# Attention output from whole probabilities on the present values and one masked half on the difference of neighbouring values, whole copies on ScalarE

## The chip, the cores and the metric

The kernel is one program on one core of a Trainium2 chip. The metric is the device time of one execution in microseconds (us), taken as the median of three runs. A profile of one more execution gives the busy time, the waits and the order of every engine: PE is TensorE (matmuls; PEld are its weight loads), DVE is VectorE, ACT is ScalarE, POOL is GpSimd, SP is SyncE, which issues most DMAs.

## The reference, cut to what matters

One decoder layer on 2048 tokens of width 1024: a mixer of three head groups (sliding-window attention, retention, pooling), then a feed-forward sublayer. Only the attention's last product is touched:

```python
kk, vv = with_prev(kb), with_prev(vb)          # each 128-query block sees the block before it and its own
band = (dist >= 0) & (dist < WINDOW)           # dist = 128 + i - j, WINDOW = 128
scores = jnp.where(valid, scores, NEG_INF)
p = jnp.exp(scores - m[..., None])
denom = p.sum(axis=-1) + jnp.exp(sink - m)
o = jnp.einsum('bnihgd,bnjhd->bnihgd', p, vv)  # 6 query heads, 2 key-value heads, 64 wide
o = o / denom
```

A query at place i of its block sees the keys after place i of the block before and the keys up to place i of its own block. So at every place j exactly one of the two keys counts, and a block's probabilities fit into one 128x128 tile per head: where j > i it holds the weight of the earlier block's key, elsewhere that of the present one's.

## The kernel before, in words

The mixer runs in four passes of 512 tokens (q = 0 to 3), each with four blocks of 128 tokens (b = 0 to 3); the feed-forward part follows. Pass 0 is written differently (`direct_in(q)` is true for it alone); passes 1 to 3 are alike. Matmuls of the projections are made of three products of high and low halves (lines L2658, L2659, L2660), so every weight unit that arrives by DMA in one of three `stage` buffers is split by ACT (`split_hi`, L1102, `ring_hi`) and then by DVE (`split_lo`, L2004, `ring_lo`), which frees the stage buffer for the next load by SP.

There is no scheduler. Each engine has one list of instructions written out by hand (`act_rounds` and `dve_rounds`, then `mixer_act` and `mixer_dve`, and `mixer_pe`), carries them out in that order, and waits on semaphores. A pass's attention lies in eight rounds (i = 0 to 7), one for each piece of work: piece i is block i // 2 and key-value head i % 2, with its three query heads side by side in 384 columns. In round i PE does eleven steps of the projection of this pass (33 matmuls), with the block's scores between the sixth and the seventh, and then:

- `att_transposes(i)` (L2826) turns the piece's three probability tiles into a PSUM bank, T0 or T1 by turns. It waits until piece i - 2 has left that bank.
- `evac_pt(i)` on DVE (L1847) reads the bank twice and writes both halves of `pt`: times the first mask (j > i) into columns 0 to 383, times the second (j <= i) into columns 384 to 767. These are the parts for the earlier and the present block.
- `att_out(b)` on PE (L2842), after six steps of rounds 2, 4 and 6 for blocks 0, 1 and 2, and after the pass's next projection for block 3, waits for pieces 2b and 2b + 1 and accumulates the first half of `pt` times the values of block b - 1 (`vtok[:, b]`) and the second times those of block b (`vtok[:, b + 1]`).

In between, DVE adds up and inverts the denominators (`softmax`, L1831 and L1833, with `rsum`, `ses` and `rinv`), ACT scales the next piece's tiles by them (`normalize`, L1137) and takes exponentials (`exps`, L1233 and L1236), and both carry projection tiles from PSUM to `zt`: `w_out` (L1129) and `evac_G` (L1225) on ACT, `w_add` (L2048) on DVE. POOL does the products of a rotation (`rot_b`, L990, two instructions for a block, from `zt` and the tables `tabs`); it starts those of blocks 0, 1 and 2 when `w_add(8)`, `w_add(9)` and DVE's own rotation step (L1861, L1866) are done. After round 7 ACT splits the units 26 and 27, takes a last tile of the projection, splits 28 and 29, takes two tangents (L1269), `yA_high(3)` (L1245) and the transposed queries and keys of the retention (`evac_qkT`, L1258), for which PE waits at `ret_scores(0)` (L2870).

The words that matter of the code, without the views of shapes:

```python
for half in range(2):                                                   # evac_pt
    dve.tensor_tensor(pt[:, k, 384 * half:384 * half + 384], (T0, T1)[k][:, 0:384], window[:, half:half + 1, :], ALU.mult)
pe.wait_ge(pt_evac.sem, pt_evac.now(q, 4 * b + 3))                      # att_out
pe.matmul(att_bank(q, b)[a:a + HEAD, 0:384], vtok[:, b + half, a:a + HEAD], pt[:, g, 384 * half:384 * half + 384], ...)
```

Of the kernel before, what the change touches and what calls it, by code (L numbers as in the profile page):

```python
# [7 lines left out]
P = 128  # L8
D = 1024
SEQ = 2048  # L10
HEAD = 64
# [13 lines left out]
NQ = SEQ // QT  # L25
NB = QT // P
# [53 lines left out]
def direct_in(q):  # L80

    return q == 0
# [65 lines left out]
def build(nc, x, xt, wmix, wup, wdn, cst, tab, onehot, gmix, gmlp, gfin, sinks, rel_bias, pool_w, pool_scale, wquad, out):  # L148
# [6 lines left out]
    with ExitStack() as ctx:  # L155
# [3 lines left out]
        def work(name, offset, shape, dt=F32):  # L159
            return at(name, KEEP + offset, shape, dt)  # L160
# [4 lines left out]
        def sem(name):  # L165
            return ctx.enter_context(nc.semaphore(name))
# [65 lines left out]
        stage = work("stage", 188416, [P, STAGE, 1024])  # L232
        xq = work("xq", 200704, [P, NB, D])

        zt_r = work("zt_r", 46208, [P, NB, 4 * 3 * P], F32R)
        rt_f = work("rt_f", 179200, [P, 12 * P])
        rt_r = work("rt_r", 179200, [P, 12 * P], F32R)
# [98 lines left out]
        x2_evac = Events(sem("x2_evac"), NT - T_OA)  # L336

        carried = Events(sem("carried"), (4, 3, 3, 3))
        wact_done = Events(sem("wact_done"), (0, 16, 16, 16))
        wdve_done = Events(sem("wdve_done"), (0, 26, 26, 26))  # L340
        vtr_done = Events(sem("vtr_done"), 1)
        v_evac = Events(sem("v_evac"), 4)
        s_done = Events(sem("s_done"), 8)
        sc_done = Events(sem("sc_done"), 16)
        rowmax_done = Events(sem("rowmax_done"), 16)
# [3 lines left out]
        norm_done = Events(sem("norm_done"), 16)  # L349
        pn_done = Events(sem("pn_done"), 24)  # L350
        ptr_done = Events(sem("ptr_done"), 8)
        pt_evac = Events(sem("pt_evac"), 16)
        o_done = Events(sem("o_done"), 4)
        yAhi_done = Events(sem("yAhi_done"), 4)
        yAlo_done = Events(sem("yAlo_done"), 4)
# [190 lines left out]
            else:  # L546
                eng.wait_ge(tile_done.sem, tile_done.now(q, T_UP1 if d == 18 else T_OR - 1 if d < 22 else NT - 1))

        A_SEQ = [("A21", c) for c in range(4)] + [("hi", c) for c in (0, 1, 3, 2)] + [("out", k) for k in (0, 1, 4, 5, 6, 7, 12, 13)]
        V_SEQ_W = ([(n, c) for n in ("S3", "S1", "S2", "S4") for c in range(4)]  # L550
                   + [("lo", c) for c in (0, 1, 3, 2)] + [("out", k) for k in (2, 3, 8, 9, 10, 11)])

        def wact(q, name, i):
            return wact_done.now(q, A_SEQ.index((name, i)))

# [22 lines left out]

        def s_hi_whole(j):
            return s_hi[:, j, :].rearrange("p (a t) -> p a t", a=2) if j in (1, 3) else s_hi[:, j, :]  # L580

        def quadrants_at(c):
            return (tsum_odd[:, :, :], tsum[:, 0, :]) if c == 3 else (tsum[:, :, :], tsum_d[:, :])

        def att_bank(q, b):
            return OB if direct_in(q) or b == 3 else T1
# [54 lines left out]
        def _(sp):  # L641
# [117 lines left out]
            mixer_loads(NQ - 1, True)  # L759

            evacuated(sp, NQ - 1, T_UP1)
            sp.wait_ge(pt_evac.sem, pt_evac.now(NQ - 1, 15))
            sp.dma_start(grow[:, :], gmlp.to_broadcast([P, D])).then_inc(gain2_full, 16)

            def load_h(p, i):
# [325 lines left out]
        def _(act):  # L1091
# [110 lines left out]
            def evac_T(q, t):  # L1202
# [6 lines left out]
                    dst = vT[:, :]  # L1209
                act.activation(dst, dense[t % 3][:, :], ACT.Copy).then_inc(z_evac.sem, 1)  # L1210

            def evac_v(q):

                act.wait_ge(vtr_done.sem, vtr_done.now(q, 0))
                act.wait_ge(carried.sem, carried.now(q, 1))
                for b in range(NB):
                    act.wait_ge(rstd_done.sem, rstd_done.now(q, b))
                    act.activation(vtok[:, b + 1, :], T0[:, b * P:(b + 1) * P], ACT.Copy, scale=rstd[:, b:b + 1]).then_inc(v_evac.sem, 1)
# [223 lines left out]
            def act_rounds(q):  # L1442

                w_out(q, 0)
                normalize(q, 0)
                w_out(q, 1)
                exps(q, 1)
                split_hi(q, 12)
                split_hi(q, 13)

                normalize(q, 1)
                split_hi(q, 14)
                split_hi(q, 15)
                exps(q, 2)
                w_out(q, 4)

                normalize(q, 2)
                w_out(q, 5)
                split_hi(q, 16)
                w_out(q, 6)  # L1460
                yA_high(q, 0)
                split_hi(q, 17)
                exps(q, 3)
                w_out(q, 7)

                normalize(q, 3)
                split_hi(q, 18)
                split_hi(q, 19)
                exps(q, 4)

                normalize(q, 4)
                split_hi(q, 20)
                split_hi(q, 21)
                yA_high(q, 1)
                split_hi(q, 22)
                exps(q, 5)
                w_out(q, 12)
                split_hi(q, 23)

                w_out(q, 13)  # L1480
                normalize(q, 5)
                exps(q, 6)
                split_hi(q, 24)
                split_hi(q, 25)
                evac_G(q, 8)

                normalize(q, 6)
                evac_G(q, 9)
                yA_high(q, 2)
                exps(q, 7)  # L1490
                tanh_of(q, 0)

                normalize(q, 7)
                evac_G(q, 10)
                tanh_of(q, 1)
                split_hi(q, 26)
                split_hi(q, 27)
                evac_G(q, 11)
# [267 lines left out]
        def _(dve):  # L1766
# [74 lines left out]
            def evac_pt(q, i):  # L1841
                k = i % 2
                dve.wait_ge(ptr_done.sem, ptr_done.now(q, i))
                if i >= 2:
                    dve.wait_ge(o_done.sem, o_done.now(q, i // 2 - 1))
                for half in range(2):
                    dve.tensor_tensor(pt[:, k, 384 * half:384 * half + 384].rearrange("p (h m) -> p h m", h=3),  # L1847
                                      (T0, T1)[k][:, 0:384].rearrange("p (h m) -> p h m", h=3),
                                      window[:, half:half + 1, :].to_broadcast([P, 3, P]), ALU.mult).then_inc(pt_evac.sem, 1)

            def yA_low(q, b):
                dve.wait_ge(yAhi_done.sem, yAhi_done.now(q, b))
# [275 lines left out]
            def dve_rounds(q):  # L2128
# [36 lines left out]
                split_lo(q, 14)  # L2165
                split_lo(q, 15)

                evac_pt(q, 1)
                softmax(q, 2)
                split_lo(q, 16)  # L2170
# [472 lines left out]
        def _(pe):  # L2643
# [169 lines left out]
            def att_transposes(q, i):  # L2813
                k = i % 2
                pe.wait_ge(pn_done.sem, pn_done.now(q, 3 * i + 2))
                if i == 0:
                    pe.wait_ge(v_evac.sem, v_evac.now(q, 3))
                elif i == 1:
                    pe.wait_ge(s_poolact, 6)
                    pe.wait_ge(rb_done.sem, rb_done.now(q, 0))  # L2820
                else:
                    pe.wait_ge(pt_evac.sem, pt_evac.now(q, 2 * i - 3))
                    if i % 2 and not direct_in(q):
                        pe.wait_ge(yAlo_done.sem, yAlo_done.now(q, (i - 3) // 2))
                for h in range(3):
                    last = pe.transpose((T0, T1)[k][:, h * P:(h + 1) * P], score_buf(i // 2)[:, k, 256 * h:256 * h + P], ident[:, :])  # L2826
                last.then_inc(ptr_done.sem, 1)

            def att_out(q, b):
                pe.wait_ge(pt_evac.sem, pt_evac.now(q, 4 * b + 3))  # L2830
                if b == 3 and not direct_in(q):
                    pe.wait_ge(wdve_done.sem, wdve(q, "out", 9))
                if b:
                    pe.wait_ge(yAlo_done.sem, yAlo_done.now(q, b - 1))
                else:
                    pe.wait_ge(ret_read.sem, ret_read.before(q, 7))
                    pe.wait_ge(ret_read.sem, ret_read.before(q, 6))
                    pe.wait_ge(v_evac.sem, v_evac.now(q, 3))
                for half in range(2):
                    for g in range(2):  # L2840
                        a = HEAD * g
                        last = pe.matmul(att_bank(q, b)[a:a + HEAD, 0:384], vtok[:, b + half, a:a + HEAD], pt[:, g, 384 * half:384 * half + 384],  # L2842
                                         start=(half == 0), stop=(half == 1))
                last.then_inc(o_done.sem, 1)

            def qk_transposes(q, b):
                pe.wait_ge(rot_done.sem, rot_done.now(q, 2 * b + 1))
                if b == 0:
                    pe.wait_ge(pt_evac.sem, pt_evac.now(q, 15))
                else:  # L2850
                    pe.wait_ge(qkT_evac.sem, qkT_evac.now(q, 2 * b - 1))
                if b >= 2:
                    pe.wait_ge(yRlo_done.sem, yRlo_done.now(q, b - 2))
                for k in range(2):
                    for c in range(3):
                        last = pe.transpose((T0, T1)[k][:, c * P:(c + 1) * P], zt[:, b, 384 * k + c * P:384 * k + (c + 1) * P], ident[:, :])  # L2856
                    last.then_inc(qktr_done.sem, 1)
# [406 lines left out]
```

## Time and profile before

| | |
|---|---|
| median of three runs | 1995.75 us (1995.33 to 1996.48) |
| the profiled execution's own time | 1996.79 us |
| its span, first to last instruction | 1995.0 us |
| mean granted TensorE clock | 0.999 |
| PE busy | 1984.3 us, 99% of the span |
| PEld busy | 1624.1 us, 81% |
| DVE busy | 1455.0 us, 73% |
| ACT busy | 943.1 us, 47% |
| POOL busy | 197.1 us, 10% |

The span leaves out what lies before the first and after the last instruction, 1.79 us in this execution, which itself took 1.04 us more than the median. Busy times are shares of the whole span and mix stages with different limits. A matmul's row is longer than the distance to the next matmul, because they overlap; so PE's waits are read from the view of waits and from the starts of neighbouring matmuls. Times of single instructions count from the start of the span. The rounds of passes 1, 2 and 3 lie at some 235 to 310, 416 to 491 and 597 to 671 us.

### The profile page before, as it was taken

What the parts mean: (1) busy time and instruction counts of PE and PEld (TensorE: products, weight loads), DVE (VectorE), ACT (ScalarE), POOL (GpSimd) and SP (SyncE); (2) the same over time, 40 slices, a digit from 0 to 9 for tenths busy, and PEclk for the clock granted to TensorE, in tenths of its full rate; (3) what the DMA queues carried; (4) which work ended last, traced back from release to release, by engine and by line L of the source; (5) the groups of instructions that cost most, each with busy time, mean ns of one, the idle gap of its engine ahead of it and who ended that gap; (6) DMA issues with size and microseconds to landing.
All of it is one profiled execution on the core that took longest, in us unless ns stands there. A gap on an engine that the chain in (4) does not pass through costs nothing.

```text
span 1995.0 us, 26208 instructions
## 1 busy us (share of the span) xinstructions
PE 1984.3 (99%) x9496; PEld 1624.1 (81%) x9496; DVE 1455.0 (73%) x2079; ACT 943.1 (47%) x1606; POOL 197.1 (10%) x278
## 2 busy tenths in 40 slices
PE   9999999999999999999999999999999999999998
PEld 7778878877887788888888888888888888888887
DVE  5786787589668868777777776767676568666667
ACT  5343754465365446454546545444433335433333
POOL 2032123203311420000000000000000001000001
PEclk9999999999999999999999999999999999999999
DMA  8445542544354343767665666778956578746572
GB/s 316 139 138 182 162 169 88 182 143 156 112 177 137 128 143 95 184 162 179 162 153 143 148 157 171 179 184 216 397 201 263 217 278 338 290 185 273 194 293 84
DMA packets 113820, 374.81 MB, mean 188 GB/s; under 512 B 11131, under 2 KB 13084, under 8 KB 96284
## 3 DMA queue, kind: packets, MB, share of 16 engines
q1 hardware_dynamic: 107248, 353.95, 55.7%
q10 hardware_dynamic: 6444, 19.19, 2.7%
q8 instruction: 76, 1.25, 0.3%
q14 instruction: 52, 0.43, 0.1%
HBM read 291.18 MB, written 81.92 MB: 187 GB/s over the span
## 4 chain that ended last, share of the span: by engine, by line
PE 93%; DVE 2%; DMA 2%; POOL 1%; ACT 1%; issue 1%; POOLq 0%; ACTq 0%; DVEq 0%
PE bank L2658 29%; PE bank L2660 28%; PE bank L2659 28%; PE bank L2809 1%; DMA u_dram<-ur 1%; PE bank L2842 1%; PE bank L2889 1%; PE bank L2892 1%; PE bank L2933 1%; PE bank L2826 1%; DVE hT_lo L1780 1%; PE bank L2856 0%; PE bank L2870 0%; PE bank L2897 0%; PE bank L2907 0%
## 5 line engine op out<-in xcount | busy, mean ns | idle before, releaser
L2658 PE MATMUL bank<-h_hi,w_lo 128*128 128x512 f32 x912 | 355.8, 390 | 0.6 <-ACT tA L1367 0.4
L2660 PE MATMUL bank<-h_hi,w_hi 128*128 128x512 f32 x912 | 354.9, 389 | 0.0
L2659 PE MATMUL bank<-h_lo,w_hi 128*128 128x512 f32 x912 | 354.9, 389 | 0.0
L2658 PE MATMUL bank<-d_hi,u_lo 128*128 128x512 f32 x896 | 348.5, 389 | 0.0
L2659 PE MATMUL bank<-d_lo,u_hi 128*128 128x512 f32 x896 | 348.5, 389 | 0.0
L2660 PE MATMUL bank<-d_hi,u_hi 128*128 128x512 f32 x896 | 348.5, 389 | 0.0
L1626 ACT ACTIVATE u_hi<-u_raw 128x1024 fp32r<-128x1024 f32 x112 | 118.5, 1058 | 327.8 <-PE bank L2660 315.5
L2418 DVE TENSOR_TENSOR u_lo<-u_raw,u_hi 128x1024 fp32r<-128x1024 f32 x112 | 137.0, 1223 | 179.9 <-ACT u_hi L1626 179.9
L2004 DVE TENSOR_TENSOR ring_lo<-stage,ring_hi 128x1024 fp32r<-128x1024 f32 x124 | 159.1, 1296 | 59.4 <-ACT ring_hi L1102 58.9
L2658 PEld LDWEIGHTS bank<-h_hi,w_lo 128*128 128x128 f32 x912 | 171.2, 188 | 36.1 <-DVE w_lo L1997 0.8
L2660 PEld LDWEIGHTS bank<-h_hi,w_hi 128*128 128x128 f32 x912 | 171.2, 188 | 35.7
L2659 PEld LDWEIGHTS bank<-h_lo,w_hi 128*128 128x128 f32 x912 | 171.2, 188 | 35.3
L2660 PEld LDWEIGHTS bank<-d_hi,u_hi 128*128 128x128 f32 x896 | 168.2, 188 | 35.0
L2658 PEld LDWEIGHTS bank<-d_hi,u_lo 128*128 128x128 f32 x896 | 168.2, 188 | 34.9
L2659 PEld LDWEIGHTS bank<-d_lo,u_hi 128*128 128x128 f32 x896 | 168.2, 188 | 34.9
L2658 PE MATMUL bank<-ring_hi,hT_lo 128*128 128x512 f32 x424 | 171.3, 404 | 0.0
L2660 PE MATMUL bank<-ring_hi,hT_hi 128*128 128x512 f32 x424 | 165.9, 391 | 0.0
L2659 PE MATMUL bank<-ring_lo,hT_hi 128*128 128x512 f32 x424 | 165.6, 391 | 0.0
L1997 DVE TENSOR_TENSOR w_lo<-wraw,w_hi 128x512 fp32r<-128x512 f32 x156 | 104.2, 687 | 78.3 <-ACT w_hi L1335 77.5
L1102 ACT ACTIVATE ring_hi<-stage 128x1024 fp32r<-128x1024 f32 x124 | 127.6, 1051 | 43.0 <-DMA stage<-in_wmix 23.9
L1335 ACT ACTIVATE w_hi<-wraw 128x512 fp32r<-128x512 f32 x156 | 96.7, 626 | 90.9 <-PE bank L2660 85.9
L1071 POOL TENSOR_TENSOR var<-ssum,epsc 128x1 f32<-128x1 f32 x15 | 3.8, 252 | 1221.5 <-ACT sqj L1641 1221.5
(258 smaller groups left out, 3322.3 us busy)
## 6 DMA issues: line engine op xcount, KB each, us to landing
u_raw<-u_dram SPq DMA_DIRECT2D x56, 1024.0 KB, 4.8
d_raw<-in_wdn SPq DMA_DIRECT2D x56, 1024.0 KB, 7.0
stage<-in_wmix SPq DMA_DIRECT2D x94, 512.0 KB, 4.0
u_dram<-ur SPq DMA_DIRECT2D x32, 1280.0 KB, 9.9
wraw<-in_wup SPq DMA_DIRECT2D x128, 256.0 KB, 4.0
e_raw<-in_wdn SPq DMA_DIRECT2D x24, 1024.0 KB, 8.9
xq<-in_x SPq DMA_DIRECT2D x28, 512.0 KB, 6.0
stage<-tw_dram SPq DMA_DIRECT2D x24, 512.0 KB, 3.8
```

What stands on the lines that cost most here:

```text
L1102: act.activation(ring_hi[:, slot(q, u), :], stage[:, u % STAGE, :], ACT.Copy).then_inc(whi_done.sem, 1)
L1335: act.activation(w_hi[w_slot(n, k)][:, :, :].rearrange("p c n -> p (c n)"), w_source(n, k), ACT.Copy).then_inc(w_hi_done, 1)
L1626: act.activation(hi[:, cell, :], src[:, 2 * h:2 * h + 2, :], ACT.Copy).then_inc(m_hi_done, 1)
L1780: dve.scalar_tensor_tensor(out=hT_lo[:, c, :], in0=xT[:, c, :], scalar=gcol[:, c:c + 1], in1=hT_hi[:, c, :].bitcast(F32), op0=ALU.mult, op ...
L1997: dve.tensor_tensor(w_lo[s][:, :, :].rearrange("p c n -> p (c n)"), w_source(n, k), w_hi[s][:, :, :].rearrange("p c n -> p (c n)").bitcast ...
L2004: dve.tensor_tensor(ring_lo[:, s, :], stage[:, u % STAGE, :], ring_hi[:, s, :].bitcast(F32), ALU.subtract).then_inc(wlo_done.sem, 1)
L2418: dve.tensor_tensor(lo[:, cell, :], src[:, 2 * h:2 * h + 2, :], hi[:, cell, :].bitcast(F32), ALU.subtract).then_inc(m_lo_done, 1)
L2658: pe.matmul(dst, al, bh, start=(first and k == 0), stop=False, skip_group_check=chain)
L2659: pe.matmul(dst, ah, bl, start=False, stop=False, skip_group_check=chain)
L2660: last = pe.matmul(dst, ah, bh, start=False, stop=(final and k == n - 1), skip_group_check=chain)
L2809: last = pe.matmul((S0, S1)[g][:, P * h:P * h + P], qT[a:a + HEAD, h, b * P:(b + 1) * P], kT[a:a + HEAD, (b + e) * P:(b + e + 1) * P], sta ...
L2826: last = pe.transpose((T0, T1)[k][:, h * P:(h + 1) * P], score_buf(i // 2)[:, k, 256 * h:256 * h + P], ident[:, :])
```

## The change

In passes 1 to 3 the attention output is formed from the whole probabilities and one masked part: with P the whole tile and M its part where j > i, P times the present values plus M times the earlier values less the present ones. Pass 0 keeps both masks.

- A new function `copy_pt(q, i)` on ACT copies the bank whole into columns 384 to 767 of `pt`. Eight calls stand in `act_rounds`, each ahead of `normalize(q, i + 1)`; that of piece 7 stands ahead of the splits of units 26 and 27.
- `evac_pt` on DVE keeps the first mask alone, and waits until ACT's copy of the same piece is done.
- A new function `v_differences(q)` on DVE, called once in a pass between the splits of unit 15 and `evac_pt(q, 1)`, writes the four differences of neighbouring value blocks into `dv`.
- `att_out` uses `dv[:, b]` in place of `vtok[:, b]` for the first half. It and the other waits for a piece wait for one mask, which stands for the copy too.

```diff
+        dv = work("dv", 24576, [P, NB, P])
...
-        wact_done = Events(sem("wact_done"), (0, 16, 16, 16))
+        wact_done = Events(sem("wact_done"), (0, 24, 24, 24))
...
-        v_evac = Events(sem("v_evac"), 4)
+        v_evac = Events(sem("v_evac"), (4, 5, 5, 5))
...
-        pt_evac = Events(sem("pt_evac"), 16)
+        pt_evac = Events(sem("pt_evac"), (16, 8, 8, 8))
...
+        def probabilities(q, i):
+            return pt_evac.now(q, 2 * i + 1 if direct_in(q) else i)
...
+            def copy_pt(q, i):
+                act.wait_ge(ptr_done.sem, ptr_done.now(q, i))
+                if i >= 2:
+                    act.wait_ge(o_done.sem, o_done.now(q, i // 2 - 1))
+                act.activation(pt[:, i % 2, 384:768], (T0, T1)[i % 2][:, 0:384], ACT.Copy).then_inc(wact_done.sem, 1)
...
                 w_out(q, 13)
+                copy_pt(q, 4)
                 normalize(q, 5)
                 exps(q, 6)
                 split_hi(q, 24)
                 split_hi(q, 25)
                 evac_G(q, 8)
+                copy_pt(q, 5)
                 normalize(q, 6)
...
                 tanh_of(q, 1)
+                copy_pt(q, 7)
                 split_hi(q, 26)
                 split_hi(q, 27)
                 evac_G(q, 11)
...
-                for half in range(2):
+                if not direct_in(q):
+                    dve.wait_ge(wact_done.sem, wact(q, "pt", i))
+                for half in range(2 if direct_in(q) else 1):
...
+            def v_differences(q):
+                dve.wait_ge(v_evac.sem, v_evac.now(q, 3))
+                dve.tensor_tensor(dv[:, :, :], vtok[:, 0:NB, :], vtok[:, 1:NB + 1, :], ALU.subtract).then_inc(v_evac.sem, 1)
...
-                pe.wait_ge(pt_evac.sem, pt_evac.now(q, 4 * b + 3))
+                pe.wait_ge(pt_evac.sem, probabilities(q, 2 * b + 1))
...
+                        v = vtok[:, b + half, a:a + HEAD] if half or direct_in(q) else dv[:, b, a:a + HEAD]
```

The order on ACT in rounds 5 and 6 of a pass, before (`zt<-bank` at L1129 is `w_out`, at L1225 `evac_G`; `sc,rsum<-sc,nmax` and `ses<-sde` are `exps`; `sc<-sc,rinv` is `normalize`):

```order
L1129 ACTIVATE zt<-bank,rstd 128x512
L1137 ACTIVATE sc<-sc,rinv 128x128 x3
L1233 ACTIVATE sc_odd,rsum<-sc_odd,nmax 128x128 x3
L1236 ACTIVATE ses<-sde 128x3
L1102 ACTIVATE ring_hi<-stage 128x1024 x2
L1225 ACTIVATE zt<-bank,rstd 128x512
L1137 ACTIVATE sc_odd<-sc_odd,rinv 128x128 x3
L1225 ACTIVATE zt<-bank,rstd 128x512
```

and now, where the copies of pieces 4 and 5 are the rows `pt<-bank`:

```order
L1136 ACTIVATE zt<-bank,rstd 128x512
L1224 ACTIVATE pt<-bank 128x384
L1144 ACTIVATE sc<-sc,rinv 128x128 x3
L1247 ACTIVATE sc_odd,rsum<-sc_odd,nmax 128x128 x3
L1250 ACTIVATE ses<-sde 128x3
L1109 ACTIVATE ring_hi<-stage 128x1024 x2
L1239 ACTIVATE zt<-bank,rstd 128x512
L1224 ACTIVATE pt<-bank 128x384
L1144 ACTIVATE sc_odd<-sc_odd,rinv 128x128 x3
L1239 ACTIVATE zt<-bank,rstd 128x512
```

Nothing else moved: each copy stands just ahead of a `normalize`, and the one of piece 5 behind two splits and a tile of the projection.

ACT at the end of the rounds, before, from `normalize(7)` on:

```order
L1137 ACTIVATE sc_odd<-sc_odd,rinv 128x128 x3
L1225 ACTIVATE zt<-bank,rstd 128x512
L1269 ACTIVATE thb<-zt 128x384
L1102 ACTIVATE ring_hi<-stage 128x1024 x2
L1225 ACTIVATE zt<-bank,rstd 128x512
L1102 ACTIVATE ring_hi<-stage 128x1024 x2
L1269 ACTIVATE thb<-zt 128x384 x2
```

and now, from the copy of piece 6 on:

```order
L1224 ACTIVATE pt<-bank 128x384
L1144 ACTIVATE sc_odd<-sc_odd,rinv 128x128 x3
L1239 ACTIVATE zt<-bank,rstd 128x512
L1283 ACTIVATE thb<-zt 128x384
L1224 ACTIVATE pt<-bank 128x384
L1109 ACTIVATE ring_hi<-stage 128x1024 x2
L1239 ACTIVATE zt<-bank,rstd 128x512
L1109 ACTIVATE ring_hi<-stage 128x1024 x2
L1283 ACTIVATE thb<-zt 128x384 x2
```

The copy of piece 7 now stands ahead of the splits of units 26 and 27 (the first `ring_hi<-stage` x2).

The order on DVE in round 1, before (L2048 is `w_add(3)`, L2004 the splits of units 14 and 15, then 16; L1847 are the masks of piece 1):

```order
L1821 TENSOR_REDUCE rmax<-sc_odd 128x3
L1823 SCALAR_TENSOR_TENSOR nmax<-rmax,nsink 128x3
L1826 TENSOR_TENSOR sde<-nmax,sinkb 128x3
L2048 SCALAR_TENSOR_TENSOR zt<-bank,rstd,zt 128x512
L2004 TENSOR_TENSOR ring_lo<-stage,ring_hi 128x1024 x2
L1847 TENSOR_TENSOR pt<-bank,window 128x384 x2
L1831 TENSOR_TENSOR rsum<-rsum,ses 128x3
L1833 RECIPROCAL rinv<-rsum 128x3
L2004 TENSOR_TENSOR ring_lo<-stage,ring_hi 128x1024
```

and now:

```order
L1843 TENSOR_REDUCE rmax<-sc_odd 128x3
L1845 SCALAR_TENSOR_TENSOR nmax<-rmax,nsink 128x3
L1848 TENSOR_TENSOR sde<-nmax,sinkb 128x3
L2077 SCALAR_TENSOR_TENSOR zt<-bank,rstd,zt 128x512
L2033 TENSOR_TENSOR ring_lo<-stage,ring_hi 128x1024 x2
L1878 TENSOR_TENSOR dv<-vtok 128x512
L1871 TENSOR_TENSOR pt<-bank,window 128x384
L1853 TENSOR_TENSOR rsum<-rsum,ses 128x3
L1855 RECIPROCAL rinv<-rsum 128x3
L2033 TENSOR_TENSOR ring_lo<-stage,ring_hi 128x1024
```

The difference of the values went in ahead of the mask of piece 1, and the masks are one instruction where they were two.

## Rows read from the trace of the kernel before

**Rows 1.** The page, part 1: engine, busy us, share, instructions.

```profile
PE 1984.3 (99%) x9496; PEld 1624.1 (81%) x9496; DVE 1455.0 (73%) x2079; ACT 943.1 (47%) x1606; POOL 197.1 (10%) x278
```

**Rows 2.** Waits, 235 to 740 us: engine, line, waited for, us, times, longest.

```profile
PE bank L2933 <- ACT hraw L1321: 0.2, 1, 0.2
...
PEld bank L2842 <- DVE pt L1847: 1.1, 3, 0.4
```

**Rows 3.** Stretch of pass 2: busy PE, PEld, DVE, ACT, POOL; clock, DMA.

```profile
416.00:502.00 86.00, 86.00 (x456) 66.05 (x455) 75.09 (x130) 49.60 (x126) 22.50 (x17) 1.00 0.45 151
```

**Rows 4.** Groups of instructions by form: count, busy us, mean ns, idle before.

```profile
L1847 DVE TENSOR_TENSOR pt<-bank,window 128x384 f32<-128x384 f32 x64 | 32.5, 550 | 3.6 <-PE bank L2826 3.6
...
L1258 ACT ACTIVATE pt<-bank 128x384 f32<-128x384 f32 x16 | 7.0, 489 | 7.2 <-PE bank L2856 6.7
...
L2365 DVE TENSOR_TENSOR wt<-wraw,wt 128x512 f32<-128x512 f32 x28 | 19.4, 693 | 2.9
```

**Rows 5.** Timeline of pass 2, round 4, DVE and POOL: start us, us, instruction, count.

```profile
454.42 1.21 DVE L2004 TENSOR_TENSOR ring_lo<-stage,ring_hi 128x1024 fp32r<-128x1024 f32 x1
455.55 0.74 DVE L2048 SCALAR_TENSOR_TENSOR zt<-bank,rstd,zt 128x512 f32<-128x512 f32 x1
456.21 1.01 DVE L1847 TENSOR_TENSOR pt<-bank,window 128x384 f32<-128x384 f32 x2
457.14 0.71 DVE L1831 TENSOR_TENSOR rsum<-rsum,ses 128x3 f32<-128x3 f32 x1
...
454.58 2.10 POOL L990 TENSOR_TENSOR rt<-zt,tabs 128x384 f32<-128x384 f32 x1 [2.32 <-DVE zt L2048]
...
456.65 1.19 POOL L990 TENSOR_TENSOR rt<-zt,tabs 128x384 f32<-128x384 f32 x1
```

**Rows 6.** Timeline of pass 2, round 1, DVE.

```profile
437.57 1.01 DVE L1847 TENSOR_TENSOR pt<-bank,window 128x384 f32<-128x384 f32 x2
```

**Rows 7.** Timeline of pass 2, rounds 3 and 5, DVE and POOL.

```profile
449.98 1.23 DVE L2004 TENSOR_TENSOR ring_lo<-stage,ring_hi 128x1024 fp32r<-128x1024 f32 x1 [1.35 <-ACT ring_hi L1102]
...
470.38 0.22 DVE L1831 TENSOR_TENSOR rsum<-rsum,ses 128x3 f32<-128x3 f32 x1
...
448.86 3.40 POOL L990 TENSOR_TENSOR rt<-zt,tabs 128x384 f32<-128x384 f32 x2 [51.65 <-DVE zt L2048]
...
468.56 2.01 POOL L990 TENSOR_TENSOR rt<-zt,tabs 128x384 f32<-128x384 f32 x1 [10.73 <-DVE zt L1866]
```

**Rows 8.** Timeline of pass 2, round 6, ACT and PE.

```profile
476.93 0.66 ACT L1225 ACTIVATE zt<-bank,rstd 128x512 f32<-128x512 f32 x1
477.49 0.97 ACT L1137 ACTIVATE sc_odd<-sc_odd,rinv 128x128 f32<-128x128 f32 x3
...
477.67 1.51 PE L2842 MATMUL bank<-pt,vtok 128*64 128x384 f32 x8
```

**Rows 9.** Timeline of pass 2, round 2, ACT and DVE.

```profile
446.73 0.67 ACT L1129 ACTIVATE zt<-bank,rstd 128x512 f32<-128x512 f32 x1
...
446.68 1.01 DVE L1847 TENSOR_TENSOR pt<-bank,window 128x384 f32<-128x384 f32 x2
```

**Rows 10.** Timeline: a place where PE waited for DVE.

```profile
511.96 0.56 DVE L1902 TENSOR_TENSOR zt<-zt,s 128x384 f32<-128x384 f32 x1
...
512.57 0.55 PE L2907 MATMUL bank<-ident,zt 128*128 128x128 f32 x3
```

**Rows 11.** Timeline of pass 2 behind round 7, DVE, ACT and PE.

```profile
489.58 1.31 DVE L2004 TENSOR_TENSOR ring_lo<-stage,ring_hi 128x1024 fp32r<-128x1024 f32 x1 [0.68 <-ACT ring_hi L1102]
...
494.50 1.06 ACT L1102 ACTIVATE ring_hi<-stage 128x1024 fp32r<-128x1024 f32 x1 [2.13 <-DMA stage<-in_wmix]
495.47 0.92 ACT L1269 ACTIVATE thb<-zt 128x384 f32<-128x384 f32 x2
...
490.54 0.49 PE L2826 MATMUL bank<-ident,sc_odd 128*128 128x128 f32 x3
...
500.75 0.94 PE L2870 MATMUL bank<-sc 64*128 64x128 f32 x12
```

More of the change, by code:

```diff
@@ L547, in released @@
                 eng.wait_ge(tile_done.sem, tile_done.now(q, T_UP1 if d == 18 else T_OR - 1 if d < 22 else NT - 1))
-        A_SEQ = [("A21", c) for c in range(4)] + [("hi", c) for c in (0, 1, 3, 2)] + [("out", k) for k in (0, 1, 4, 5, 6, 7, 12, 13)]
+        A_SEQ = [("A21", c) for c in range(4)] + [("hi", c) for c in (0, 1, 3, 2)] + [("out", 0), ("out", 1), ("pt", 0), ("out", 4), ("pt", 1), ("out", 5), ("out", 6), ("out", 7), ("pt", 2), ("pt", 3),
+                 ("out", 12), ("out", 13), ("pt", 4), ("pt", 5), ("pt", 6), ("pt", 7)]
         V_SEQ_W = ([(n, c) for n in ("S3", "S1", "S2", "S4") for c in range(4)]
@@ L761, in _ @@
             evacuated(sp, NQ - 1, T_UP1)
-            sp.wait_ge(pt_evac.sem, pt_evac.now(NQ - 1, 15))
+            sp.wait_ge(pt_evac.sem, pt_evac.now(NQ - 1, 7))
             sp.dma_start(grow[:, :], gmlp.to_broadcast([P, D])).then_inc(gain2_full, 16)
@@ L1449, in act_rounds @@
                 split_hi(q, 13)
+                copy_pt(q, 0)
                 normalize(q, 1)
@@ L1455, in act_rounds @@
                 w_out(q, 4)
+                copy_pt(q, 1)
                 normalize(q, 2)
@@ L1464, in act_rounds @@
                 w_out(q, 7)
+                copy_pt(q, 2)
                 normalize(q, 3)
@@ L1469, in act_rounds @@
                 exps(q, 4)
+                copy_pt(q, 3)
                 normalize(q, 4)
@@ L1491, in act_rounds @@
                 tanh_of(q, 0)
+                copy_pt(q, 6)
                 normalize(q, 7)
@@ L2166, in dve_rounds @@
                 split_lo(q, 15)
+                v_differences(q)
                 evac_pt(q, 1)
@@ L2821, in att_transposes @@
                 else:
-                    pe.wait_ge(pt_evac.sem, pt_evac.now(q, 2 * i - 3))
+                    pe.wait_ge(pt_evac.sem, probabilities(q, i - 2))
                     if i % 2 and not direct_in(q):
@@ L2837, in att_out @@
                     pe.wait_ge(ret_read.sem, ret_read.before(q, 6))
-                    pe.wait_ge(v_evac.sem, v_evac.now(q, 3))
+                    pe.wait_ge(v_evac.sem, v_evac.now(q, 3 if direct_in(q) else 4))
                 for half in range(2):
@@ L2841, in att_out @@
                         a = HEAD * g
-                        last = pe.matmul(att_bank(q, b)[a:a + HEAD, 0:384], vtok[:, b + half, a:a + HEAD], pt[:, g, 384 * half:384 * half + 384],
+                        v = vtok[:, b + half, a:a + HEAD] if half or direct_in(q) else dv[:, b, a:a + HEAD]
+                        last = pe.matmul(att_bank(q, b)[a:a + HEAD, 0:384], v, pt[:, g, 384 * half:384 * half + 384],
                                          start=(half == 0), stop=(half == 1))
@@ L2848, in qk_transposes @@
                 if b == 0:
-                    pe.wait_ge(pt_evac.sem, pt_evac.now(q, 15))
+                    pe.wait_ge(pt_evac.sem, probabilities(q, 7))
                 else:
```

## The prediction

> **What bounds the kernel now.** I read the page first: PE is busy 99% of the span, DVE 73%, ACT 47% [rows 1]. Because matmul rows overlap, that share alone proves little, so I read the waits next: from 235 to 740 us, which holds the three changed passes, PE waited 0.2 us in all, and its weight loads waited 1.1 us for the masks, 0.35 us once a pass [rows 2]. A stretch of 86 us over the rounds of pass 2 has PE busy in all of it at full clock, DVE 75.09 us and ACT 49.60 us [rows 3]; passes 1 and 3 repeat these figures within 0.4 us, and their single instructions within a few hundredths, so I work out pass 2 and count it three times. What follows: no work taken from DVE can shorten PE's list, and the change costs only what it makes PE wait. The question is how late the probabilities become.
>
> **The work moved.** A mask takes 550 ns, the nearest copy (same bank size, PSUM to SBUF, ACT) 489 ns, and the nearest subtraction of 512 columns within SBUF 693 ns [rows 4]. Two masks and the start of the next instruction lie 0.93 us apart (456.21 to 457.14 [rows 5]), so a mask occupies DVE for 0.465 us; the subtraction, by a 0.74 us instruction that occupies 0.66 [rows 5], some 0.61 us. DVE loses 24 masks, 11.2 us, and gains 3 subtractions, 1.8 us: 9.4 us less. ACT gains 24 copies, 11.7 us, against 36 us idle in 86 [rows 3]. PE's list is as long as before: two of the four operands of `att_out` have another name. All of this hides under PE. But copy and mask of one piece now follow each other over two engines: ready to PE costs 0.49 + 0.03 + 0.55 us, no less than two masks, and the mask must wait for the place of the copy in ACT's list.
>
> **Round by round, pass 2.** Shifts against the trace:
> - Piece 0: ACT is free in time; DVE saves one mask and runs 0.465 us early.
> - Piece 1: it saves another and spends 0.61 on the values: the masks, 437.57 to 438.58 before [rows 6], end 0.32 us early at 438.26. POOL is idle here (51.65 us until 448.86 [rows 7]), so I take 0.69 us for the subtraction; slowed as other instructions are beside POOL (below) it would take up to 2.1, and then piece 1 would be 1.1 us late.
> - Piece 2: ACT has `exps(3)` and `w_out(7)` ahead of the copy. `w_out(7)` started at 446.73 and lets the next start 0.56 us later (476.93 to 477.49 is the same kind [rows 8]): 0.32 us early, the copy runs from 446.97 to 447.46 and the mask ends at 448.04. Before, DVE had been done at 447.69 [rows 9]. So DVE, and with it `normalize(3)`, `exps(4)` and POOL's rotation, is 0.35 us late.
> - Piece 3: the copy is early enough, and the mask saves 0.465. Whether this helps is decided by POOL. `rsum` (L1831), a sum of three numbers in each partition, took 0.71 us at 457.14 (0.22 a round later [rows 7]) and ended with POOL's second rotation instruction (456.65 + 1.19) [rows 5]; a split of 1.21 us likewise held up the first from 454.58 to 456.68. After the change `rsum` stands 1.13 + 0.66 + 0.465 = 2.255 us behind that split's start, and POOL's second instruction 456.65 - 454.42 = 2.23 us behind it, both moved alike. I take it that POOL is first by these 0.025 us: `rsum` ends with POOL again and the shift stays at 0.35 us late. The bound on the other side is that DVE is first, as the split at 449.98 was in round 3: it came between POOL's two instructions from 448.86 on, which took 3.40 us together [rows 7], not twice 1.19: then `rsum` ends at 457.20 in place of 457.85, 0.65 us early.
> - Piece 4: `rsum` at 470.38 ended with POOL's instruction (468.56 + 2.01) [rows 7]. This one was started by DVE itself, so the shift, 0.35 late or 0.65 early, is passed on and the saved mask gains nothing.
> - Piece 5, the term that counts: ACT carries out `exps(6)`, the splits of units 24 and 25 and `evac_G(8)` before the copy. `evac_G(8)` started at 476.93 [rows 8], now at 477.28; the copy runs from 477.84 to 478.33, the mask from 478.36 to 478.91. `att_out(2)` started at 477.67 [rows 8] and now waits for that mask. From the end of a DVE instruction to the PE instruction that waited for it lie 0.05 us (511.96 + 0.56 to 512.57 [rows 10]). **PE starts at 478.96, 1.3 us late.**
> - Pieces 6 and 7 have slack: PE itself is now 1.3 us later, and needs piece 7 only behind the pass's next projection.
> - Behind round 7 the copy of piece 7 holds up the split of unit 26, whose low half frees the buffer for unit 29. From the end of the transposes (490.54 + 0.49 [rows 11]): copy 0.49, split 1.06, low half 1.31, then 3.61 us until the next split in this buffer (490.89 to 494.50), 0.97 to the tangents, 0.92 for both, and three copies from PSUM (`yA_high(3)` and two transposed halves) at 0.49, in all 9.83 us, less 0.1 for each of four neighbouring pairs on ACT (476.93 + 0.66 against 477.49 [rows 8]): 9.43. `ret_scores(0)` came 9.72 us behind the transposes [rows 11]. Cost 0, with 0.3 us to spare.
>
> **Sum:** 3 x 1.3 = 3.9 us. Against the profiled execution's 1996.79 that is 2000.7; that execution lay 1.04 us above the median, so on the median 1995.75 + 3.9 = **1999.6 us**. A measurement of this kernel can tell about 0.2%, 4 us, from no change: my forecast lies at that very edge, just inside "no change".
>
> The Trainium skill, in SBUF — State Buffer, section Who interferes with whom, says of a DVE instruction with two SBUF inputs and a GpSimd one that reads SBUF that the first to issue holds their common port for the whole instruction and the other blocks. The rows of `rsum` agree; by this rule alone the 0.025 us decide for POOL and the sum is 3.9 us, by the split of [rows 7] it would be 0.9.
>
> **The rivals.**
> 1. *DVE is first at piece 3.* For it: [rows 7], and 0.025 us is little. Then `evac_G(8)` starts at 476.28, the mask ends at 477.91, PE waits 0.3 us a pass: 0.9 us, 1996.7 us.
> 2. *All is hidden*: something earlier than I see makes the copies early, and PE never waits: 1995.8 us. Against it: `evac_G(8)` followed the splits without a gap.
> 3. *Slower beyond doubt*: at the end of the rounds the wait moves to `ret_scores(0)`. The place is the copy of piece 7 ahead of the splits; it decides as soon as the reload of unit 29 comes over 0.3 us later than 3.61 us. A reload 1 us later costs PE 0.7 us a pass, 2.1 more: some 2001.7 us. Against it: the reload takes as long in all three passes, within 0.15 us.
> 4. *Faster*: DVE at 75 of 86 us is what PE secretly waits for. The most that the rows let it return is the 1.1 us of weight loads and the 0.2 us [rows 2]: 1994.5 us. More would need waits that no row shows; were the whole 9.4 us of DVE on the path, it would be 1986.4.
>
> For the fourth speaks the Trainium skill, Perfetto Trace Analysis: section Identifying the Most-Contended Engine calls matmul busy time no good measure of headroom, and section Optimizing Scalar/DVE Operations advises giving work to ScalarE where DVE is saturated. By that the 9.4 us could come back. This trace agrees with the first in so far as the loads are busy 81%, but its waits show no place where PE would get anything back.
>
> **How the numbers follow.** The forecast (POOL first, 1.3 us a pass) has 0.55, rival 1 0.20, rival 2 0.07, rival 3 0.13, rival 4 0.05. Faster by over 0.2%: rival 4, 0.05. The forecast lies on the bound, and a few hundredths of a microsecond a pass move it across: I give 0.30 of it to within and 0.25 to slower. Slower by over 0.2%: 0.25 + 0.13 = 0.38; within: 0.30 + 0.20 + 0.07 = 0.57. The range from 1996.2 to 2001.2 us takes in the forecast, rival 1 and the near part of rival 3; it leaves out rivals 2 and 4 and the rest of 3, some 0.17. The forecast's own range is 1998.9 to 2000.4.
>
> **What would show it.** PE's waits should have a new row, `att_out` (weight loads of `pt`) waiting for the masks, about 1.3 us three times; ACT's row before each `att_out(2)` should show a copy that starts some 0.2 us behind PE's old start; `rsum` in round 4 should still take 0.5 to 1.2 us; DVE's busy time falls by about 9 us, ACT's rises by about 11. I am wrong on the race if `rsum` of round 4 takes 0.2 us and the wait is 0.3 us; on the end of the rounds if `ret_scores(0)` waits; and in the whole reading if PE's waits are as before, or if the time falls by more than 4 us.

## The result, and the profile after

The changed kernel takes 1999.93 us (median of 17 runs, 1998.49 to 2000.93) where the kernel before takes 1996.18 us (17 runs beside them): a ratio of 1.0020, 95% interval 1.0013 to 1.0027. The forecast was 1999.6 us. The profiled execution took 1999.96 us, its span is 1998.2 us, and its mean granted clock 0.999.

The page's part 1 answers to [rows 1]: DVE has lost 10.3 us of busy time and ACT gained 9.0, while PE's busy time is what it was.

```profile
PE 1983.8 (99%) x9496; PEld 1624.2 (81%) x9496; DVE 1444.7 (72%) x2058; ACT 952.1 (48%) x1630; POOL 196.1 (10%) x278
```

So the work moved as meant, and the time went up. The stretch of [rows 3] shows where. In these 86 us PE is now idle for 1.37 us, at full clock, and DVE is busy for 70.20 us where it was 75.09:

```profile
416.00:502.00 86.00, 84.63 (x445) 64.82 (x444) 70.20 (x119) 51.24 (x132) 18.32 (x14) 1.00 0.42 141
```

The view of the waits, again from 235 to 740 us (engine, line, waited for, us in all, times, longest), differs from [rows 2] in these rows above all:

```profile
PEld bank L2873 <- DVE pt L1871: 5.4, 3, 1.8
PE bank L2873 <- DVE pt L1871: 4.1, 3, 1.4
...
PEld bank L2901 <- ACT sc L1272: 0.7, 2, 0.4
```

L2873 is `att_out` and L1871 the mask: PE waits three times for 1.4 us, each time at `att_out(2)`. The row of `ret_scores` (L2901) is of weight loads alone; its matmuls wait for nothing.

The timeline of pass 2, rounds 5 and 6 (start us, us, instruction, count, and in brackets the idle time before and what ended it), answers to [rows 8]:

```profile
476.39 1.99 ACT L1109 ACTIVATE ring_hi<-stage 128x1024 fp32r<-128x1024 f32 x2
478.29 0.66 ACT L1239 ACTIVATE zt<-bank,rstd 128x512 f32<-128x512 f32 x1
478.86 0.47 ACT L1224 ACTIVATE pt<-bank 128x384 f32<-128x384 f32 x1
...
479.46 0.56 DVE L1871 TENSOR_TENSOR pt<-bank,window 128x384 f32<-128x384 f32 x1 [2.31 <-ACT pt L1224]
...
478.31 0.39 PE L2690 MATMUL bank<-ring_hi,hT_hi 128*128 128x512 f32 x1
480.07 0.54 PE L2873 MATMUL bank<-pt,dv 128*64 128x384 f32 x2 [1.37 <-DVE pt L1871]
```

The two splits, `evac_G(8)` and the copy of piece 5 follow each other on ACT; DVE has stood idle for 2.31 us when the copy lets it go; PE stands until the mask's end at 480.02. Round 4 of the same pass, DVE and POOL, answers to [rows 5]:

```profile
455.80 1.22 DVE L2033 TENSOR_TENSOR ring_lo<-stage,ring_hi 128x1024 fp32r<-128x1024 f32 x1
...
457.59 0.55 DVE L1871 TENSOR_TENSOR pt<-bank,window 128x384 f32<-128x384 f32 x1
458.06 1.17 DVE L1853 TENSOR_TENSOR rsum<-rsum,ses 128x3 f32<-128x3 f32 x1
...
458.02 1.18 POOL L997 TENSOR_TENSOR rt<-zt,tabs 128x384 f32<-128x384 f32 x1
```

Unrounded, POOL's second rotation instruction started 0.033 us ahead of `rsum` (0.022 in pass 1, 0.033 in pass 3), and `rsum`, three numbers in each partition, took 1.17 us and ended with it. The view of the tiles `pt` and `dv` (duration minimum/median/maximum in ns, first and last start; then the idle time that a releaser ended) answers to [rows 4]:

```profile
L1871 DVE TENSOR_TENSOR pt<-bank,window x40: 545/550/559, 58.9 to 678.3; 128x384 f32<-128x384 f32 x40
L1224 ACT ACTIVATE pt<-bank x24: 462/470/495, 247.5 to 675.7; 128x384 f32<-128x384 f32 x24
...
  ACT pt L1224: 11.2, 9
...
L1878 DVE TENSOR_TENSOR dv<-vtok x3: 682/683/683, 255.9 to 620.3; 128x512 f32<-128x512 f32 x3
```

The copy takes 470 ns, the subtraction 683 ns and runs undisturbed; nine masks of 24 waited for a copy (pieces 2, 5 and 6 of each pass), for 11.2 us together.

Last, the end of the rounds, where the forecast saw the other danger:

```profile
501.81 0.86 ACT L1272 ACTIVATE sc<-bank 128x384 f32<-128x384 f32 x2
...
503.12 0.38 PE L2901 MATMUL bank<-sc 64*128 64x128 f32 x2
```

The transposed halves are done at 502.67, 0.45 us before PE takes them up at 503.12 with no idle time before it.

### The profile page after: what moved, and what is told of

Same layout as the page of the kernel before. It is cut to its first block, busy times and chain, and to the rows that moved or that the text cites. A ratio compares the mean times of both kernels' runs of the same rounds, so it can differ in the third digit from the quotient of the medians.

```text
span 1998.2 us, 26235 instructions
## 1 busy us (share of the span) xinstructions
PE 1983.8 (99%) x9496; PEld 1624.2 (81%) x9496; DVE 1444.7 (72%) x2058; ACT 952.1 (48%) x1630; POOL 196.1 (10%) x278
## 3 DMA queue, kind: packets, MB, share of 16 engines
q8 instruction: 76, 1.25, 0.3%
## 4 chain that ended last, share of the span: by engine, by line
PE 85%; DVE 8%; ACT 3%; issue 2%; POOL 2%; ACTq 0%; DVEq 0%; POOLq 0%
PE bank L2688 27%; PE bank L2690 26%; PE bank L2689 26%; DVE ring_lo L2033 2%; POOL qT L1041 1%; ACT ring_hi L1109 1%; PE bank L2839 1%; PE bank L2920 1%; DVE sc_odd L1833 1%; DVE pt L1871 1%; PE bank L2964 1%; DVE hT_lo L1802 1%; DVE rmax L1843 1%; PE bank L2923 0%; PE bank L2873 0%
```

## The experiments

All edits are made to the changed kernel. The diffs are cut: the list from which a semaphore's counts are worked out follows the moved calls and is left out, and line numbers shift by the added lines (the mask, L1871, is L1872 or L1874 in some runs, `att_out`, L2873, is L2874 or L2876). Where a run has one execution alone, its time says little (the changed kernel's own lie between 1998.49 and 2000.93), and the waits of its trace are what is read. The first experiment asks whether the whole loss hangs on one place in ACT's list.

**copy5_early: the copy of piece 5 ahead of the splits**

```diff
                 exps(q, 6)
+                copy_pt(q, 5)
                 split_hi(q, 24)
                 split_hi(q, 25)
                 evac_G(q, 8)
-                copy_pt(q, 5)
```

> The changed kernel with one call moved: the copy of piece 5 stands behind exps(6), ahead of the splits of units 24 and 25 and of evac_G(8). My theory: the whole loss lies at att_out(2), 1.44 us a pass, because that copy stands behind those three. Moved, the copy can run at about 476.4 to 476.9 us of the span, the mask goes when DVE's rotation step is done (about 477.15) and ends at about 477.7; PE could take att_out(2) at the earliest at about 478.6. So the row of att_out waiting for the masks (4.1 us of matmuls, 5.4 of weight loads) goes down to below 0.3 and 1.5 us, and the time returns to that of the kernel before, within 0.5 us (about 3.5 to 4 us less than the changed kernel). Rival A, the loss is spread (the difference of the values, other late copies, more work on ACT): the row shrinks, but at least 1 us of the loss stays. Rival B, the wait moves on: evac_G(8) and the splits come 0.37 us later, and a new row of the waits shows 0.3 us a pass or more for them.

Measured: 1996.13 us (11 runs), the kernel before beside it 1995.89 (15 runs), ratio 1.0001, interval 0.9992 to 1.0010. From 235 to 755 us no row of PE or of its weight loads waiting for the masks is left. The timeline of round 6 (ACT, DVE, PE):

```profile
474.56 0.47 ACT L1224 ACTIVATE pt<-bank 128x384 f32<-128x384 f32 x1
...
475.23 0.55 DVE L1871 TENSOR_TENSOR pt<-bank,window 128x384 f32<-128x384 f32 x1
...
476.50 0.39 PE L2690 MATMUL bank<-ring_hi,hT_hi 128*128 128x512 f32 x1
476.82 0.54 PE L2873 MATMUL bank<-pt,dv 128*64 128x384 f32 x2
```

The mask ends 1.04 us before PE needs it. This also gives the undisturbed distance of `att_out(2)` from the matmul before it, 0.32 us, against 480.07 - 478.31 = 1.76 in the changed kernel: 1.44 us of loss in pass 2 (1.41 and 1.44 in passes 1 and 3). This distance, less 0.32, is the measure of the loss from here on. Nothing else in the change costs anything that the waits show (the interval of the time alone would leave room for up to 2 us); rivals A and B of this run's expectation fall.

**more5: three more copies ahead of the copy of piece 5**

```diff
+        spare = work("spare", 26624, [P, 3, 340])
...
+                for n in range(3 if i == 5 else 0):
+                    act.activation(spare[:, n, :], (T0, T1)[i % 2][:, 0:340], ACT.Copy)
                 act.activation(pt[:, i % 2, 384:768], ...)
```

> The changed kernel with three more copies on ACT (340 columns each, into unused space) directly ahead of the copy of piece 5, some 0.34 us each, 1.02 us in all. They compute nothing that is used. My theory: the copy of piece 5 is on the path with slope 1, so PE's wait at att_out(2) grows from 1.44 to 2.46 us a pass and the time by 3.1 us over the changed kernel (to about 1.0035 of the kernel before). Rival, the wait at att_out(2) is set by something else that ends just behind (DVE's own list, the rotation on POOL): the wait grows by less than 0.5 us a pass and the time by less than 1.5 us.

Measured: 2007.06 us (4 runs), ratio 1.0059, interval 1.0044 to 1.0074: 7.1 us over the changed kernel in place of 3.1. The loss ahead of `att_out(2)` is 2.45 us in each pass, as theory has it, so the slope is 1. What theory did not have stands behind the wait. Timeline of PE at `att_out(2)` in passes 1, 2 and 3:

```profile
298.68 1.55 PE L2876 MATMUL bank<-pt,dv 128*64 128x384 f32 x4 [2.39 <-DVE pt L1874]
...
483.40 0.87 PE L2876 MATMUL bank<-pt,dv 128*64 128x384 f32 x4 [2.38 <-DVE pt L1874]
...
666.65 1.23 PE L2876 MATMUL bank<-pt,dv 128*64 128x384 f32 x4 [2.38 <-DVE pt L1874]
```

The same four matmuls take 0.87 us in pass 2, and 1.55 and 1.23 in passes 1 and 3. The granted clock (the third figure from the end) of three stretches says why:

```profile
298.60:301.50 2.90, 2.82 (x9) 0.83 (x9) 2.87 (x5) 1.56 (x4) 1.38 (x2) 0.50 0.00 0
...
483.40:486.00 2.60, 2.60 (x13) 1.47 (x14) 2.57 (x4) 1.94 (x5) 1.30 (x2) 1.00 0.00 0
...
666.60:669.00 2.40, 2.35 (x8) 0.69 (x8) 2.37 (x3) 1.56 (x4) 1.35 (x2) 0.59 0.00 0
```

After the wait of pass 1 PE went on at the lower level, 1.2 GHz, and came back to 2.4 GHz by 302 us (1.00 from 302 to 305); in pass 3 it fell within `att_out(2)`; in pass 2 not at all. Set matmul against matmul, PE lost 1.45 us more in pass 1 and 1.57 us more in pass 3 than in pass 2. Three waits longer by 1.0 us and these 3.0 us make 6.1 of the 6.4 us by which the two profiled executions differ. In the changed kernel itself the clock stayed at 1.00 around all three waits.

**one_wait: the mask waits for the copy alone**

```diff
-                dve.wait_ge(ptr_done.sem, ptr_done.now(q, i))
-                if i >= 2:
-                    dve.wait_ge(o_done.sem, o_done.now(q, i // 2 - 1))
                 if not direct_in(q):
                     dve.wait_ge(wact_done.sem, wact(q, "pt", i))
+                else:
...
```

> The changed kernel, where the mask on DVE (passes 1 to 3) waits only for ACT's copy, which itself has waited for the transposes and for att_out; the other two waits are dropped. The handover from the end of ACT's copy to the start of the mask took 0.13 us where I had taken 0.03. Theory 1: the separate semaphore instruction ahead of the mask (0.05 us, then 0.045 to the mask) is the difference. Then the handover is 0.03 to 0.05 us at pieces 2 and 5, the mask of piece 2 is 0.09 earlier, this carries to evac_G(8), and PE's wait at att_out(2) falls by about 0.18 us a pass, from 1.44 to 1.26. Theory 2: a handover from ACT to DVE just takes 0.13 us here: nothing moves by more than 0.03 us.

Measured: 1999.54 us in one execution. Its timeline of ACT and DVE at piece 5, and its waits from 235 to 755 us:

```profile
478.82 0.47 ACT L1224 ACTIVATE pt<-bank 128x384 f32<-128x384 f32 x1
...
479.32 0.56 DVE L1872 TENSOR_TENSOR pt<-bank,window 128x384 f32<-128x384 f32 x1 [2.21 <-ACT pt L1224]
```

```profile
PEld bank L2874 <- DVE pt L1872: 4.7, 3, 1.6
...
PE bank L2874 <- DVE pt L1872: 3.4, 3, 1.2
```

The mask now starts 0.03 us behind the copy's end, and the loss is 1.19, 1.17 and 1.25 us in the three passes, 0.23 less than in the changed kernel, against 0.18 expected. Theory 1 holds: in the changed kernel DVE carried a semaphore instruction of 0.05 us (479.37 to 479.42) between the copy and the mask.

**dve34: the whole copies of pieces 3 and 4 back on DVE**

```diff
-                copy_pt(q, 3)
...
-                copy_pt(q, 4)
...
+                    if i in (3, 4):
+                        dve.tensor_copy(pt[:, k, 384:768], (T0, T1)[k][:, 0:384])
+                    else:
+                        dve.wait_ge(wact_done.sem, wact(q, "pt", i))
```

> The changed kernel with the whole copies of pieces 3 and 4 given back to DVE (ahead of the mask, as the second mask was), so ACT has two copies less a pass. My theory: there the saved DVE time (0.465 us each) was worth nothing, since rsum ends with POOL's rotation instruction whether it starts 0.465 us earlier or not. So rsum of round 4 starts at about 458.5 us of the span in place of 458.06 and still ends with POOL's instruction at about 459.2; that of round 5 likewise at 471.9; the wait at att_out(2) stays 1.4 us a pass, within 0.15. Rival, DVE's own work counts there: the shift grows by 0.465 to 0.93 us and the wait to 1.9 to 2.4 us a pass (1.4 to 2.8 us more time).

Measured: 2000.44 us in one execution; the wait of the matmuls at `att_out(2)` is 4.1 us, as in the changed kernel. DVE in rounds 4 and 5 of pass 2:

```profile
458.50 0.72 DVE L1851 TENSOR_TENSOR rsum<-rsum,ses 128x3 f32<-128x3 f32 x1
...
471.74 0.23 DVE L1851 TENSOR_TENSOR rsum<-rsum,ses 128x3 f32<-128x3 f32 x1
```

One more instruction of 0.465 us on DVE, and `rsum` starts that much later and takes that much less: 0.72 for 1.17, and 0.23 for 0.69. It ends at 459.22 and 471.97, as in the changed kernel (459.23 and 471.96). DVE's time was worth nothing at these two places.

**pool_nudge: POOL's second instruction of block 1 is late by a tiny fill**

```diff
+        spare = work("spare", 26624, [P, 3, 340])
...
                 for e in range(2):
+                    if e and b == 1 and not direct_in(q):
+                        pool.memset(spare[:, 0, 0:1], 0.0)
                     pool.tensor_tensor(dst[:, :, :, e], ...)
```

> The changed kernel with one tiny fill (one column of unused space, passes 1 to 3) on POOL between the two rotation instructions of block 1, so that the second comes some 0.1 us later. It computes nothing that is used. In round 4 POOL's second instruction was 0.033 us ahead of DVE's rsum, and rsum then took 1.17 us. My theory: which of the two comes first decides. Now rsum is first, takes about 0.2 us, DVE is 1.0 us earlier from there on, evac_G(8) and the copy of piece 5 as well, and PE's wait at att_out(2) falls from 1.44 to about 0.45 us a pass (3 us less than the changed kernel, about 1997). Rival, rsum is held up by POOL whatever the order (or what bounds piece 5 lies elsewhere): the wait stays above 1.2 us.

Measured: 1996.72 us in one execution. Timeline of DVE and POOL in round 4, then the waits:

```profile
456.74 0.15 DVE L1856 TENSOR_TENSOR rsum<-rsum,ses 128x3 f32<-128x3 f32 x1
...
456.68 0.10 POOL L999 MEMSET spare<- 128x1 f32 x1
...
456.74 1.22 POOL L1000 TENSOR_TENSOR rt<-zt,tabs 128x384 f32<-128x384 f32 x1
```

```profile
PEld bank L2876 <- DVE pt L1874: 2.2, 3, 0.8
...
PE bank L2876 <- DVE pt L1874: 1.0, 3, 0.3
```

A fill of 0.10 us on an engine that is busy for a tenth of the time takes 3.1 us off PE's waits: `rsum` takes 0.15 us in place of 1.17, and the loss is 0.40 us a pass in place of 1.44. That is rival 1 of the prediction, made to happen; it had put this at 0.3. Which of the two was first the rows do not tell here: the starts lie within 0.008 us of each other, POOL's 0.001 us ahead in passes 2 and 3, and `rsum` took 0.15 us all the same. A case with a clear order stands in the kernel before, in round 6 of pass 2, where `rsum` was 0.02 us ahead of POOL and took 0.15 us:

```profile
476.63 0.15 DVE L1831 TENSOR_TENSOR rsum<-rsum,ses 128x3 f32<-128x3 f32 x1
...
476.65 1.19 POOL L990 TENSOR_TENSOR rt<-zt,tabs 128x384 f32<-128x384 f32 x1
```

**copy2_early: the copy of piece 2 ahead of w_out(7)**

```diff
                 exps(q, 3)
+                copy_pt(q, 2)
                 w_out(q, 7)
-                copy_pt(q, 2)
```

> The changed kernel with the copy of piece 2 ahead of w_out(7), right behind exps(3). My theory: DVE's lateness of 0.35 us begins there, since the mask waits for a copy that stands behind w_out(7), a tile of 0.56 us. Moved, the mask of piece 2 starts about 0.56 us earlier (about 447.96 us of the span in place of 448.52); POOL's rotation is started by DVE and moves along, so the race in round 4 stays as it is (rsum still 1.1 to 1.2 us), and PE's wait at att_out(2) falls by 0.56, from 1.44 to about 0.9 us a pass (1.7 us less in all). Rival A, the race turns: rsum takes 0.2 us and the wait at att_out(2) vanishes. Rival B, the mask of piece 2 was not what made DVE late (its time is swallowed by POOL in round 4 as that of pieces 3 and 4): the wait stays above 1.3 us.

Measured: 1998.01 us in one execution. DVE at piece 2 and in round 4, then the waits:

```profile
447.10 0.56 DVE L1871 TENSOR_TENSOR pt<-bank,window 128x384 f32<-128x384 f32 x1 [0.57 <-ACT pt L1224]
...
456.64 1.16 DVE L1853 TENSOR_TENSOR rsum<-rsum,ses 128x3 f32<-128x3 f32 x1
```

```profile
PEld bank L2873 <- DVE pt L1871: 3.7, 3, 1.2
...
PE bank L2873 <- DVE pt L1871: 2.4, 3, 0.8
```

The loss is 0.87 us in every pass, 0.57 less than in passes 2 and 3 of the changed kernel. (The mask of piece 2 stands 1.42 us earlier than in the changed kernel's trace; 0.85 of it, by which DVE and PE are ahead there from the start of the pass on, come from the program's start and the shorter wait of pass 1, 0.57 from the move.) `rsum` still loses by 0.03 us: both engines were moved alike.

**all_dve: the algebra alone**

```diff
-                copy_pt(q, 0)
...
-                copy_pt(q, 7)
...
+                    dve.tensor_copy(pt[:, k, 384:768], (T0, T1)[k][:, 0:384])
```

> The algebra of the change alone: the whole copies of passes 1 to 3 are made by DVE, directly ahead of the mask, as the second mask was before; the difference of the values stays, ACT has no copies. My theory: the only new cost is the subtraction on DVE (0.6 us) between the splits of round 1 and piece 1. PE waits at att_out(0) for about 0.34 us a pass (subtraction at 438.51 us of the span, copy 439.11, mask 439.58 to 440.13, PE 440.18 in place of 439.84); DVE is then about 0.3 us later than before, and the 0.96 us that the masks of piece 5 had in hand cover that, so att_out(2) does not wait. In all about 1.0 us over the kernel before (1.0005, 1997 us). Rival, the difference is what costs (its wait carried on through all rounds): a wait at att_out(2) of 0.3 us a pass or more beside that at att_out(0), 2 us or more over the kernel before.

Measured: 1997.01 us (10 runs), the kernel before beside it 1996.07 (14 runs), ratio 1.0005, interval 0.9996 to 1.0015. The waits:

```profile
PEld bank L2868 <- DVE pt L1866: 2.1, 3, 0.7
...
PE bank L2868 <- DVE pt L1866: 0.8, 3, 0.3
```

All three lie at `att_out(0)`, which comes 0.34 us late in each pass; `att_out(2)` follows its neighbour at the usual distance (477.73 behind 477.42). The time is 0.94 us above that of before, 1.0 was expected; since the interval includes no difference, it is the waits that bear this out. The copies on ACT do earn something in the change: with them DVE is early enough for the subtraction, and `att_out(0)` waits for nothing.

**more7: three more copies ahead of the copy of piece 7**

```diff
-                for n in range(3 if i == 5 else 0):
+                for n in range(3 if i == 7 else 0):
```

(against `more5`)

> The changed kernel with three more copies on ACT (340 columns each, into unused space) directly ahead of the copy of piece 7, some 1.0 us in all. They compute nothing that is used. In the changed kernel the last transposed half for ret_scores(0) ended at 502.67 us of the span and PE took it up at 503.12 without a wait; with 0.07 for the handover about 0.4 us lay between. My theory (the chain of copy, split 26, its low half, reload of unit 29, two tangents, three copies has slope 1): a new wait at ret_scores(0) of about 0.6 us a pass, 1.9 us over the changed kernel, about 2002 us; the wait at att_out(2) stays 1.4 us. Rival A, the reload of unit 29 does not hang on the copy of piece 7 (another load or another engine ends later): no new wait, time as the changed kernel. Rival B, the reload moves into busier DMA and takes longer: more than 1 us a pass.

Measured: 2003.09 us (5 runs), ratio 1.0037, interval 1.0024 to 1.0050: 3.2 us over the changed kernel, where 1.9 was expected. The waits from 235 to 755 us:

```profile
PEld bank L2876 <- DVE pt L1874: 5.3, 3, 1.8
PE bank L2876 <- DVE pt L1874: 4.0, 3, 1.4
...
PEld bank L2904 <- ACT sc L1275: 3.1, 3, 1.1
...
PE bank L2904 <- ACT sc L1275: 1.8, 3, 0.7
PE bank L2941 <- DVE zt L1934: 1.4, 3, 0.6
```

The chain is real, and `ret_scores` (L2904) waits the 0.6 us a pass that theory gave. Theory missed the next place: some 12 us later PE waits once more, 0.47 us a pass, for the scaled output of the retention (L1934, taken up at L2941), which the changed kernel has only as 1.7 us of weight loads. The two traces, set side by side, show what brings it. The copies make DVE's list late by their whole 1.0 us from the split of unit 26 on, and POOL's behind it, which starts with DVE's `up` and ends in the factor for this output. In pass 2 POOL's first instruction of that chain started at 505.80 us in place of 503.48, 2.32 later, of which this run was late by 1.28 ahead of the copies. At `ret_scores(0)` the slack spares PE a part of this lateness, and here, where there is no slack, it meets the rest: it lost 0.72 us at the first place and 0.26 us more at the second, 1.0 in all, the whole length of the copies (1.0 in passes 1 and 3 too).

No experiment points to a kernel that beats the one before: with the wait gone, copy5_early is level with it.

## Why the prediction was right

- *PE's list bounds the kernel, and DVE's time is worth nothing by itself.* Shown: 10.3 us of DVE time went, and with the wait removed (copy5_early) the time is that of before. Rivals 2 and 4 fall. Rival 4's bound had been read short, since weight loads also waited 1.7 us for the retention's scaled output and 1.0 us for low halves, both DVE's; but both waits are in the changed kernel as they were. Of the busy times the prediction put DVE's fall at about 9 us (10.3) and ACT's rise at about 11 (9.0): a copy of 0.47 us overlaps with its neighbour on ACT by 0.1, and that was left out of the sum. Neither size bears on the time.
- *Pieces 0 and 1.* The subtraction took 0.683 us, as 0.69 was taken, and POOL did not disturb it.
- *Piece 2, 0.35 us late.* It began there, as said: moving this copy by the length of `w_out(7)` moved the wait by 0.57 us a pass. The lateness was 0.44 us and not 0.35, since the handover took longer (below).
- *Piece 3, the race.* Forecast by 0.025 us, found at 0.033, with `rsum` at 1.17 us, and shown by pool_nudge to decide 1.04 us a pass. The Trainium skill, SBUF — State Buffer, section Who interferes with whom, has the first to issue hold the common port for the whole instruction; the rows agree (1.17 us where POOL started 0.033 us sooner, 0.15 where `rsum` started 0.02 us sooner). The order was in part luck: 0.025 us is not much more than the rounding of the rows that it was added up from, and a tenth of a microsecond on POOL would have made rival 1 the result.
- *Piece 4, the saved mask gains nothing.* Shown by dve34.
- *Piece 5, 1.3 us a pass.* The place, the order and the mechanism were right; the mis-sized term is the handover from ACT to the mask: put at 0.03 us, it took 0.13 (479.33 to 479.46), because a mask that waits for three semaphores has an instruction of its own ahead of it; one_wait, without it, gives 0.03. It counts twice, at piece 2 and at piece 5; copies of 0.47 us in place of 0.49 took a little of it back. So the loss was 1.43 us a pass in place of 1.3, in all 4.3 us in place of 3.9; the medians differ by 3.75, and the interval of the ratio reaches from 2.6 to 5.4 us. The prediction took 4 us for the least that can be told from no change; with 17 runs on each side 3.75 can. The Trainium skill, Perfetto Trace Analysis, section Identifying Dependency Chains, says that such instructions may be put in ahead of one that waits for several engines; this trace has one, of 0.05 us.
- *Behind round 7, cost 0 with 0.3 us to spare.* Cost 0 is right; some 0.4 us were to spare (0.45 less the handover). more7 shows that rival 3's place and its condition were real, and that its price was too low: a chain later by 1.0 us cost PE 1.0 us a pass and not 0.7, since the part that the slack takes off at `ret_scores(0)` comes back at a second wait.

## What to carry to other kernels

Price a moved step by its place in the other engine's list, and not by its length: a copy of 0.47 us cost 1.44 because three instructions, 2.5 us in all, stood between it and the place three lines further up, where the waits show no cost of it. Before counting saved time, look at whether the engine's next instruction ends with that of another engine; where it does, the saving ends there too, and an order decided by hundredths of a microsecond decides the rest. Where the engine that bounds waits for next to nothing (here 0.2 us in 505), work given from one of the others to another has next to nothing to win and can add a wait.

## What the runs showed of the hardware

- A sum of three numbers a partition on DVE took from 0.15 to 1.17 us, as it stood to one instruction of POOL: 0.15 where it started 0.02 us ahead of it, 1.17 where it started 0.033 us behind, and 0.72, 0.69 and 0.23 where it came later still and ended with it.
- An instruction of DVE that waits for three semaphores started 0.13 us behind the end of the ACT instruction that it waited for last, one that waits for that alone 0.03 us.
